# Low weight parts of the gate, branch and output projections on VectorE in place of GpSimd

### Which function is being tuned?

```python
# second block, 2 layers; D_MODEL = 1024, SEQ = 256, all float32
h = rms_norm(x, norm_mix_w[l])
proj = h @ w_in                          # q k v qi ki wi z xbc dt g_attn g_ssd
a = dsa_attention(q, k, v, qi, ki, wi)
b = mamba2_branch(z, xbc, dt_raw, ...)   # y * silu(z), then a norm over 4 groups of 512
merged = sigmoid(g_attn) * (a @ w_proj_attn) + sigmoid(g_ssd) * (b @ w_proj_ssd)
x = x + merged @ w_out
h = rms_norm(x, norm_ffn_w[l])
u = causal_dwconv(h @ w_up, conv_w, conv_b)
x = x + (silu(u[..., :FFN_DIM]) * u[..., FFN_DIM:]) @ w_down
```

### What does the change do?

VectorE makes the low parts of `w2_g`, `w2_pa`, `w2_ps` and `w2_o` too: 48 chunks per layer, 96 in all. GpSimd keeps those of all other weights.

```diff
     for n_, c_ in enumerate(split_chunks):
-        who = "vector" if wplan[c_][0] in ("w2_up", "w2_dn") else "pool"
+        who = "vector" if wplan[c_][0] in ("w2_up", "w2_dn", "w2_g", "w2_pa", "w2_ps", "w2_o") else "pool"
         low_counts[who] += 1
         low_turn[n_] = (who, low_counts[who])
```

### What does the profiler show before the change?

One profiled execution on the slowest core, in us unless ns is written; L12 is line 12 of the kernel. 1 busy time (PEld: TensorE's weight loads), 2 busy tenths in 40 slices (PEclk: granted clock), 3 DMA queues, 4 the chain that ended last, 5 costly groups with the idle time before them and its releaser, 6 DMA issues.

```text
span 2468.0 us, 27240 instructions
## 1 busy us (share of the span) xinstructions
PE 2087.5 (85%) x9974; PEld 1535.3 (62%) x9974; DVE 1407.3 (57%) x2698; ACT 971.1 (39%) x1733; POOL 983.2 (40%) x562
## 2 busy tenths in 40 slices
PE   6896798847777878777799699889989969997998
PEld 1585566823332333333698477789978857876997
DVE  2785665466666676664167434257734663334776
ACT  1430344322121212221445556355554546554554
POOL 1151246544444444341676336700047643582000
PEclk9898899979999898999999899999999989998999
DMA  8141455469999999998444223445544432353553
GB/s 321 40 136 36 151 204 187 146 274 421 421 421 421 421 421 422 421 422 341 135 159 150 77 69 113 162 152 185 188 149 161 145 103 69 105 169 128 188 188 103
DMA packets 106245, 526.00 MB, mean 213 GB/s; under 512 B 11904, under 2 KB 11904, under 8 KB 72576
## 3 DMA queue, kind: packets, MB, share of 16 engines
q1 hardware_dynamic: 66960, 244.78, 30.3%
q0 software_dynamic: 38720, 275.96, 27.1%
q10 hardware_dynamic: 432, 3.53, 0.3%
HBM read 523.17 MB, written 1.05 MB: 212 GB/s over the span
## 4 chain that ended last, share of the span: by engine, by line
PE 58%; DMA 22%; DVE 11%; ACT 5%; issue 4%; POOL 1%; DVEq 0%; SPq 0%; ACTq 0%; POOLq 0%
PE psum L781 57%; DMA pair_rows<-in_peer_uv,arena 12%; DMA arena<-in_peer_uv,arena 5%; DMA wring<-in_peer_uv,arena 4%; DVE arena L1570 1%; DVE arena L2050 1%; ACT w_hi L1233 1%; POOL w_lo L2284 1%; ACT arena L1244 1%; PE psum L827 1%; DMA wring<-in_w_ada 1%; DVE arena L2062 1%; ACT arena L1249 1%; DVE a_lo L1565 1%; DVE dve_junk L1570 1%
## 5 line engine op out<-in xcount | busy, mean ns | idle before, releaser
L2284 POOL TENSOR_TENSOR w_lo<-wring,w_hi 128x1024 fp32r<-128x1024 f32 x282 | 697.3, 2485 | 799.1 <-ACT w_hi L1233 756.9
L1233 ACT ACTIVATE w_hi<-wring 128x1024 fp32r<-128x1024 f32 (+1 forms) x414 | 434.1, 1053 | 387.7 <-PE psum L781 343.1
L781 PE MATMUL psum<-w_hi,a_hi 128*128 128x512 f32 (+1 forms) x1056 | 416.1, 394 | 46.1 <-POOL w_lo L2284 35.0
L781 PE MATMUL psum<-w_lo,a_hi 128*128 128x512 f32 (+1 forms) x1056 | 411.0, 389 | 0.0
L781 PE MATMUL psum<-w_hi,a_lo 128*128 128x512 f32 (+1 forms) x1056 | 410.4, 389 | 0.0
L781 PE MATMUL psum<-arena 128*128 128x512 f32 (+7 forms) x1142 | 338.5, 455 | 84.7 <-ACT arena L1376 51.5
L781 PE MATMUL psum<-a_hi,w_hi 128*128 128x256 f32 x1312 | 376.0, 287 | 13.4 <-POOL w_lo L2284 6.3
L781 PE MATMUL psum<-a_lo,w_hi 128*128 128x256 f32 x1312 | 374.6, 285 | 0.0
L781 PE MATMUL psum<-a_hi,w_lo 128*128 128x256 f32 x1312 | 374.3, 285 | 0.0
L781 PE MATMUL psum<-pair_rows,arena 128*128 128x512 f32 x512 | 257.6, 662 | 76.8 <-ACT arena L1376 76.8
L781 PEld LDWEIGHTS psum<-arena 128*128 128x128 f32 (+2 forms) x1142 | 184.3, 200 | 220.9 <-issue 162.1
(11 more groups left out here) (212 smaller groups left out, 2428.2 us busy)
## 6 DMA issues: line engine op xcount, KB each, us to landing
wring<-in_w_up SPq DMA_DIRECT2D x88, 512.0 KB, 3.8
wring<-in_w_xbc SPq DMA_DIRECT2D x48, 512.0 KB, 3.5
wring<-in_w_dn SPq DMA_DIRECT2D x44, 512.0 KB, 3.6
wring<-in_w_adaT SPq DMA_DIRECT2D x32, 512.0 KB, 4.2
wring<-in_w_qkv SPq DMA_DIRECT2D x32, 512.0 KB, 4.1
wring<-in_w_z SPq DMA_DIRECT2D x32, 512.0 KB, 3.5
wring<-in_w_g SPq DMA_DIRECT2D x32, 512.0 KB, 3.4
wring<-in_w_ps SPq DMA_DIRECT2D x32, 512.0 KB, 3.5
```

Of the source, the lines that this page charges most:

```text
L781: mm = lambda o, a, b, start, stop: nc.tensor.matmul(o, a, b, start=start, stop=stop, skip_group_check=True)
L1233: a.reaches(A(w_hi[:, n % SPLIT_RING, 0:width], wring[:, c % RING, 0:width], ACT.Copy), hi_ready, n + 1)
L2284: nc.gpsimd.tensor_tensor(w_lo[:, r, 0:width], wring[:, c % RING, 0:width], w_hi[:, r, 0:width].bitcast(F32), ALU.subtract).then_inc(lo_re ...
```

### How long did it take before?

| | |
|---|---|
| time, median of 3 runs | 2470.83 us (2470.22 to 2472.56) |
| profiled execution | 2469.79 us, span 2468.0 us, mean granted clock 0.936 |
| PE busy | 2087.5 us (85%) |
| DVE busy | 1407.3 us (57%) |
| ACT busy | 971.1 us (39%) |
| POOL busy | 983.2 us (40%) |
| chain that ended last | PE 58%, DMA 22%, DVE 11%, ACT 5%, issue 4%, POOL 1% |

### Did it help?

Change in run time: +0.73%.

| | before | after |
|---|---|---|
| time, median | 2471.12 us (2470.22 to 2472.56, 4 runs) | 2489.48 us (2486.73 to 2491.36, 4 runs) |
| ratio to before | | 1.0073, 95% interval 1.0058 to 1.0088 |
| profiled execution | 2469.79 us, span 2468.0 us | 2486.73 us, span 2484.9 us |

The account below looks back on a forecast made before the run. TensorE was taken to bound the kernel where the change acts. Per layer, plus 11.8 us in the attention projection and minus 2.3 in the merge gave plus 9.5, 19 in two, rounded up to 20: 2491 us, range 2476 to 2504.

Parts of the forecast that it names:

- VectorE has room, the moved low parts cost nothing as such: VectorE makes a low part in 1.22 us and has idle time, so the 96 moved ones cost nothing as such.
- TensorE stops behind chunk 3, resumes at 1535.9 us and ends the projection at 1548.8, 11.8 us later than before: Attention projection: TensorE runs out at about 1524.1, starts chunk 4 at 1535.9, ends at 1548.8: plus 11.8 us per layer.
- The chain of y shortens once GpSimd is idle beside it: Normalization of y: VectorE's two long steps at about 4.9 us in place of 6.7, the chain ending near 1534.6.
- The lower clock after the pause costs about 2 us: Attention projection after the pause: about 2 us more for the clock on top of 10.9 us for four chunks.
- Minus 2.3 us in the merge: Merge behind the SSD projection: additions fall from 2.1 to 0.7 us; minus 2.3 us left after one low part behind them.
- Net plus 9.5 us per layer: Attention projection and merge together: plus 9.5 us per layer, plus 19 in two, rounded up to 20.
- The gate stage costs nothing: Gate stage: VectorE waits there anyway, so nothing was counted.
- The way to the other side: Low parts of chunks 4 to 7 do not hold TensorE up: about 5 us off each layer, 2461 us; faster 0.08.

### Why was the prediction right?

It forecast 2491 us in a range of 2476 to 2504; measured were 2489.48 us, ratio 1.0073 (1.0058 to 1.0088).

**The main cause.** Each 128x1024 chunk of a weight is split into a high part by ScalarE and then a low part by GpSimd or VectorE, and TensorE can finish no chunk whose low part is not written. VectorE runs one program in order, and it makes a low part only just ahead of a wait that lets the part be due. For chunks 4 to 6 of the eight of the attention projection that wait stands behind the normalization of y. TensorE therefore stood still for 11.13 us in the first layer and 11.14 us in the second, released by VectorE's low part, where before it had waited 1.78 us for GpSimd. With only the 16 low parts of this projection (8 per layer) on VectorE the kernel took 2499.6 us, no faster than with all 96 moved; with the other 80 moved and these left on GpSimd it took 2475.79 us, 1.0011 of before; and with all 96 moved but three per layer placed ahead of VectorE's idle wait for the standard deviations it took 2476.47 us, 1.0012 of before. The last run changes only the order, so the place is the cause of about 15 of the 18 us; the engine's load and the number of low parts can account for no more than the 3 us or so that are left.

**Step by step.**

- *VectorE has room, the moved low parts cost nothing as such.* Right within a few microseconds: 80 of the 96 cost 1.1 thousandths (0.1 to 2.1), about 2.7 us. The prediction put this at nothing. What they cost lies partly in three low parts of the SSD projection ahead of VectorE's last two reads of the attention projection, 3.48 us, which the prediction did not count by itself.
- *TensorE stops behind chunk 3, resumes at 1535.9 us and ends the projection at 1548.8, 11.8 us later than before.* Measured 1537.2 and 1549.8. TensorE's rows lie 1.8 us later from before the pause on, mostly because of the attention stage (below), so in itself it resumed 0.5 us and ended 0.8 us sooner than forecast. The kernel before had ended the projection at 1537.3, not 1537.0, so the projection grew by 10.7 us, not 11.8.
- *The chain of y shortens once GpSimd is idle beside it.* Predicted 4.9 us for each of the two long steps in place of 6.7; measured 4.49.
- *The lower clock after the pause costs about 2 us.* Measured 12.57 us for four chunks that take 10.9 at full clock, so 1.7 us, with a granted clock of 0.61 in the first 3.8 us.
- *Minus 2.3 us in the merge.* The additions fell from 2.11 to 0.69 us as forecast, and from VectorE's first low part of y to the end of the merge 1.9 us came back (52.25 us before, 50.38 after). But 0.7 us went ahead of that: from ScalarE's last high part behind the attention projection to VectorE's first low part of y it took 2.2 us instead of 1.5, since VectorE now makes a low weight part of its own in between. So minus 1.2 us is left, and the term was 1.1 us too large.
- *Net plus 9.5 us per layer.* From the product with z (just ahead of the normalization of y) to the end of the merge the layers are 9.35 and 9.30 us longer. That this is so close is partly luck: the projection was forecast 1.1 us too long and the gain in the merge 1.1 us too large, and the two errors cancel. Further on, at the norm behind the output projection, plus 8.8 and 7.6 us are left: in the second layer the kernel before had started that projection at a low clock (0.53 from 2233 to 2237) and the kernel after did not (1.00).
- *The gate stage costs nothing.* From the scaling of X, ahead of the SSD scan, to the product with z both layers grew by 0.2 us. The 16 low parts per layer of the gate projection, 1.23 us each, fell into VectorE's waits for ScalarE.
- *Not foreseen: the clock in the attention stage.* From the first row maxima of the softmax to the scaling of X the stage took 49.56 and 50.98 us before and 51.23 and 49.54 us after (layers 1 and 2), so plus 1.7 and minus 1.4. In the first layer after, the last eight value products took 5.37 us instead of 3.67, with a granted clock of 0.67 in place of 1.00, behind a pause of 3.15 us where it had been 3.19. With all but the attention projection moved they took 3.67 us behind the same 3.15. In the second layer before, a stretch of 10 us ran at 0.66, which ran at 1.00 after. In the first layer the three other kernels all took 49.5 us, whichever engine made the low parts of the gate projection. In the second layer the two kernels in which GpSimd made them took 51.0 us and the three in which VectorE did 49.5; with one trace of each, it is not shown that the engine has a hand in it. What sets the moment of such a fall was not settled; over two layers it nearly cancels.

**The way to the other side did not come.** It would have needed TensorE not to wait for chunks 4 to 7. Even with the attention projection left on GpSimd the kernel was not faster than before: the two long steps of y then keep their 6.7 us, and low parts of the SSD projection stand in VectorE's way. With three low parts per layer placed earlier the long steps took 4.5 us, but TensorE still paused for 4.09. A kernel with the short steps and no pause was not run.

**How the slow additions come about.** With only the attention projection on VectorE, the addition of two SBUF rows begun at 1600.99 ended at 1603.03, 0.55 us after GpSimd's low part that had begun at 1600.10 and ended at 1602.48; the next one ended 0.53 us after the next low part. The product with one PSUM operand, 1600.26, took 0.69 us beside the same GpSimd instruction. Alone, the addition takes 0.69 us too. The Trainium skill states in "SBUF — State Buffer", section "Who interferes with whom", that a VectorE instruction with two SBUF inputs contends with a GpSimd instruction that reads SBUF, that the port pair they share is an exclusive lock, and that the order of issue decides who blocks. The trace agrees. That GpSimd's instructions suffer too is seen in the kernel before, where single low parts beside VectorE's long steps took up to 4.46 us against 2.40. The Trainium skill says in "PSUM — Partial Sum Buffer", section "Engine vs sequencer instructions", that the queues of ScalarE, VectorE and GpSimd are strict FIFO. The trace agrees: VectorE waited 9.20 us for the standard deviations, though the high part of chunk 4, from which the low part is computed, was ready since 1519 us, and made that low part only behind the steps that its program had ahead of it.

### What carries over to other kernels?

An engine with idle time is no free place for a producer: what counts is the point of its program at which the new work can be issued, and which wait stands ahead of it. Look in that engine's timeline for a long wait during which the consumer of the new work is still busy with other work, and issue the new work ahead of that wait: here one line, issuing three low parts per layer before VectorE's wait of 9.20 us, took the ratio to the kernel before from 1.0073 to 1.0012, about 15 of 18 us. It did not make the kernel faster than before. A move off GpSimd also speeds up VectorE's operations with two SBUF inputs (6.7 to 4.5 us for a pair), but only in those stretches in which GpSimd really falls idle.

### What did the runs show of the hardware beyond what was expected?

The clock at the start of the output projection differed between kernels with the same pauses ahead of it. Behind the merge TensorE waited 4.25 us and then 1.44 in the first layer of the kernel before, where the four microseconds behind the start ran at 1.00; with only the attention projection moved it waited 4.25 and 1.41 us, and 8 us around the start ran at 0.50. From the end of the merge to the next norm the two took 30.7 and 33.1 us. So a stage behind the change moved by 2.3 us in a layer, and no instruction of the change explains it; kernels that differ by as little are told apart only by repeated runs, not by one trace.
